# Attention steps in another order, and a 16-row key chunk laid out as 128 rows

### Which function is being tuned?

```python
# first block: keys are concat([meta (16), x (512)])
ret = retention(rq, rk, rv)              # 4 heads, dk 128, dv 256: (q k^T * decay) v, causal
diff = diff_attention(dq, dk, dv, lam)   # 8 heads: (softmax(q1 k1^T) - lam softmax(q2 k2^T)) v, causal
merged = g0 * (ret @ wb0) + g1 * (diff @ wb1) + g2 * (conv @ wb2)

# second block: 256 context tokens beside the 512
o_na = neighbourhood_attention(...)      # 8 heads of 64, one softmax over window + context
o_mla = softmax(q k^T * 96 ** -0.5) v    # 8 heads, 768 keys, rope on 32 of 96
y = g_na * (o_na @ w_o_na) + g_mla * (o_mla @ w_o_mla)
```

### Which lines change?

It has four parts.

- Retention and differential attention: the chunk of 16 keys is handled as 128 rows. The transposes and the scores take 128 columns, of which the last 112 belong to the next chunk; zeros written once (in the retention scores, and in the values of differential attention) make their share of the product nothing.
- Neighbourhood attention: on ScalarE the exponentials of the first tile come ahead of the second copy of the values, and the high part of the pair before comes later. VectorE takes the reciprocal of two columns and spreads it afterwards, and the low part of the pair before comes later.
- The start of MLA: VectorE turns the key and the first query before it splits three weight slices; one of two key copies comes later. TensorE gets a wait for the eviction of the first keys.
- MLA's heads: VectorE takes a reciprocal of one column and spreads it; the head's output step comes ahead of the gate's product. ScalarE splits the next slice first, then keeps half of the output, then does the sigmoid.

The changed lines, with a line around them:

```diff
@@ -530,10 +530,10 @@
-        def meta_pT(t, n):
-
-            a = P if t == 4 else 512 + P * t
-            return A[1][0:META, a:a + n]
+        def diff_pT_at(t, c):
+
+            a = P if (t, c) == (4, 0) else 512 + P * (c - t // 4)
+            return A[1][:, a:a + P]
@@ -884,7 +884,7 @@
                     w = ST_W[c]
-                    pe.matmul(A[c % 2][0:n, 0:w], rk[:, q0:q0 + n], rq[:, SEQ - w:SEQ],
+                    pe.matmul(A[c % 2][:, 0:w], rk[:, q0:q0 + P], rq[:, SEQ - w:SEQ],
                               start=True, stop=True).then_inc(r_sc, 1)
@@ -893,17 +893,17 @@
                         a = (t - 1) * RET_DV + half * P
-                        dst = A[1][0:n, half * P:half * P + P] if t == 0 else A[0][:, a:a + P]
-                        last = tr(dst, rvT[half][:, q0:q0 + n])
+                        dst = A[1][:, half * P:half * P + P] if t == 0 else A[0][:, a:a + P]
+                        last = tr(dst, rvT[half][:, q0:q0 + P])
                 last.then_inc(r_vt, 1)
...
                     for c in range(t, -1, -1):
-                        k0, kn = TILES[c]
+                        k0 = TILES[c][0]
                         a = ST_AT[c] + q0 - max(k0, META)
-                        last = pe.matmul(dst, rST[0:kn, a:a + n], rV[0:kn, c, :], start=(c == t), stop=(c == 0))
+                        last = pe.matmul(dst, rST[:, a:a + n], rV[:, c, :], start=(c == t), stop=(c == 0))
                 last.then_inc(r_pv, 1)
@@ -987,10 +987,9 @@
                     p = dL[t % 2][0]
-                    for c in range(t, 0, -1):
-                        tr(A[1][:, 512 + P * (c - 1):512 + P * (c - 1) + n],
-                           p[0:n, TILES[c][0]:TILES[c][0] + P], n)
-                    tr(meta_pT(t, n), p[0:n, 0:META], n).then_inc(d_tr, 1)
+                    for c in range(t, -1, -1):
+                        last = tr(diff_pT_at(t, c), p[0:n, TILES[c][0]:TILES[c][0] + P], n)
+                    last.then_inc(d_tr, 1)
@@ -998,8 +997,7 @@
                     for c in range(t, -1, -1):
-                        kn = TILES[c][1]
-                        last = pe.matmul(A[1][0:n, 256:384], dT[t % 2][0:kn, c, 0:n], dV[0:kn, c, :],
+                        last = pe.matmul(A[1][0:n, 256:384], dT[t % 2][:, c, 0:n], dV[:, c, :],
                                          start=(c == t), stop=(c == 0))
@@ -1430,6 +1428,7 @@
             unit(Count(U_MLA + 1), CKH, CKL, G2, kc=2)
+            pe.wait_ge(evicted[Count(U_MLA + 1).slot], val(Count(U_MLA + 1).turns() + 2))
             with pe.Fori(0, 3) as i:
@@ -1572,7 +1571,7 @@
                 act.activation(rV[:, 1:5, :], A[0][:, :].rearrange("p (t n) -> p t n", t=4), ACT.Copy)
-                act.activation(rV[0:META, 0, :], A[1][0:META, 0:RET_DV], ACT.Copy).then_inc(r_v, 1)
+                act.activation(rV[:, 0, :], A[1][:, 0:RET_DV], ACT.Copy).then_inc(r_v, 1)
                 for k in (4, 5):
@@ -1598,6 +1597,9 @@
+            act.activation(dV[:, 0, :], ident, ACT.Copy, scale=0.0)
+            act.drain()
+
             def diff_project(u, k, e):
@@ -1636,9 +1638,11 @@
                     act.wait_ge(d_tr, val(cnt(5 - t)))
-                    act.activation(dT[t % 2][0:META, 0, 0:n], meta_pT(t, n), ACT.Copy)
-                    act.activation(dT[t % 2][:, 1:t + 1, :],
-                                   A[1][:, 512:512 + P * t].rearrange("p (c n) -> p c n", n=P),
+                    c0 = t // 4
+                    if c0:
+                        act.activation(dT[t % 2][:, 0, :], diff_pT_at(t, 0), ACT.Copy)
+                    act.activation(dT[t % 2][:, c0:t + 1, :],
+                                   A[1][:, 512:512 + P * (t + 1 - c0)].rearrange("p (c n) -> p c n", n=P),
                                    ACT.Copy).then_inc(d_at, 1)
@@ -1935,12 +1939,13 @@
                     act.wait_ge(n_tab, 1)
-                for half, (c, n) in enumerate(((0, 5), (5, 4))):
+                def copy_v(half):
+                    c, n = ((0, 5), (5, 4))[half]
                     act.wait_ge(n_vt, val(turn(i, half + 1 + 2 * p, 4)))
...
                                    ACT.Copy).then_inc(n_v, 1)
-                if 2 * i + p:
-                    na_high(2 * i + p - 1)
+
+                copy_v(0)
                 for t in range(NT):
@@ -1950,9 +1955,13 @@
                     last.then_inc(n_exp, 1)
+                    if t == 0:
+                        copy_v(1)
                     act.wait_ge(n_tr, val(turn(i, t + 1 + NT * p, 2 * NT)))
...
                                    ACT.Copy).then_inc(n_at, 1)
+                    if t == 0 and 2 * i + p:
+                        na_high(2 * i + p - 1)
                     if t in (1, 2):
@@ -2034,19 +2043,19 @@
                         mla_high(t)
+                if isinstance(i, int):
+                    split(una + 2, kg)
+                else:
+                    split_turned(una + 2, kg)
+                act.wait_ge(k_pv, val(turn(i, 1 + e, 2)))
+                r, s = 64 * e, 64 * (1 - e)
+                act.activation(mx[r:r + VD, :], MLA_OT[s:s + VD, :], ACT.Copy).then_inc(k_oc, 1)
                 done(una)
...
                                bias=col_b[:, bass.ds(i * 2 + (48 + e), 1)]).then_inc(evicted[una.slot], 1)
-                act.wait_ge(k_pv, val(turn(i, 1 + e, 2)))
-                r, s = 64 * e, 64 * (1 - e)
-                act.activation(mx[r:r + VD, :], MLA_OT[s:s + VD, :], ACT.Copy).then_inc(k_oc, 1)
-                if isinstance(i, int):
-                    split(una + 2, kg)
-                else:
-                    split_turned(una + 2, kg)
                 split(una + 3, ko)
@@ -2247,6 +2256,8 @@
+            dve.memset(rST[:, 0:ST_W[0]], 0.0)
+            dve.drain()
             dve.wait_ge(decay_in, 16)
@@ -2778,19 +2789,24 @@
                     dve.drain()
-                    rec = dve.reciprocal(nrc[:, t, :].rearrange("p (e n) -> p e n", e=2),
-                                         nst[:, 6, :].unsqueeze(2).to_broadcast([P, 2, NA_HD]))
+                    dve.reciprocal(nst[:, 7, :], nst[:, 6, :])
+
+                def spread(t):
+                    dve.drain()
+                    rec = dve.tensor_copy(nrc[:, t, :].rearrange("p (e n) -> p e n", e=2),
+                                          nst[:, 7, :].unsqueeze(2).to_broadcast([P, 2, NA_HD]))
                     if t == NT - 1:
...
                 split(u + 4)
-                if c:
-                    na_low(c - 1)
                 for t in range(NT):
...
                         logits(t + 1)
+                    spread(t)
+                    if t == 0 and c:
+                        na_low(c - 1)
                     if t == 1:
@@ -2842,7 +2858,6 @@
                 dve.tensor_scalar(qsc[:, k, :], tok_rstd[:, 0:NT], sign * QK ** -0.5, None, ALU.mult)
-            split(Count(U_LORA + 10))
             dve.wait_ge(rope_in, 32)
@@ -2855,9 +2870,9 @@
             rotate(mkr[R, CTX:T2], mkr[QK:P, CTX:T2])
+            split(Count(U_LORA + 10))
             dve.drain()
-            for k in range(2):
-                dve.tensor_copy(mks[k][R, :], mkr[R, :])
+            dve.tensor_copy(mks[0][R, :], mkr[R, :])
@@ -2906,7 +2921,9 @@
                         k_ad, 1)
-                    rec = dve.reciprocal(mrc[:, t, :], mst[:, t % 2, 2:3].to_broadcast([P, P]))
+                    dve.reciprocal(mst[:, t % 2, 3:4], mst[:, t % 2, 2:3])
+                    dve.drain()
+                    rec = dve.tensor_copy(mrc[:, t, :], mst[:, t % 2, 3:4].to_broadcast([P, P]))
                     if t == NT - 1:
@@ -2927,6 +2944,7 @@
                     split_turned(una + 2, kg)
+                mla_out(i, e)
                 done(una + 1)
@@ -2938,15 +2956,14 @@
                     row_max(i, NT * (e + 1))
-                mla_out(i, e)
-                if more:
                     mla_v(i, 1 + e)
-            split_turned(Count(U_MLA + 2), 6)
-            split(Count(U_MLA + 3), 2)
             dve.drain().then_inc(k_o, 1)
             mla_turn(Count(U_MLA), 0)
+            split_turned(Count(U_MLA + 2), 6)
             row_max(0, 0)
+            split(Count(U_MLA + 3), 2)
+            dve.tensor_copy(mks[1][R, :], mkr[R, :])
             mla_v(0, 0)
...
                 for e in range(2):
```

### What did one profiled run look like?

One profiled execution on the slowest core, in us unless ns is written; L12 is line 12 of the kernel. 1 busy time (PEld: TensorE's weight loads), 2 busy tenths in 40 slices (PEclk: granted clock), 3 DMA queues, 4 the chain that ended last, 5 costly groups with the idle time before them and its releaser, 6 DMA issues.

```text
span 2918.1 us, 42679 instructions
## 1 busy us (share of the span) xinstructions
PE 2828.7 (97%) x14934; PEld 2320.0 (80%) x14934; DVE 1520.5 (52%) x2307; ACT 1168.5 (40%) x1817; POOL 36.3 (1%) x28
## 2 busy tenths in 40 slices
PE   8999999999999999999999999999999999899998
PEld 6778878779987788879998878887777778788887
DVE  3325455555564666567754484465456554433334
ACT  4323455432222332246643242345655543432223
POOL 0000000000000000000000000000000000000000
PEclk9999999999999999999999999989999999899999
DMA  4224221243343455536653333331111123133332
GB/s 116 72 65 130 81 57 56 67 137 114 117 139 113 124 154 162 166 108 180 179 162 94 94 92 95 94 93 51 51 43 47 42 55 97 53 92 94 94 94 87
DMA packets 504140, 288.81 MB, mean 99 GB/s; under 512 B 17593, under 2 KB 483978, under 8 KB 503898
## 3 DMA queue, kind: packets, MB, share of 16 engines
q1 hardware_dynamic: 504026, 287.33, 33.5%
HBM read 285.20 MB, written 2.10 MB: 98 GB/s over the span
## 4 chain that ended last, share of the span: by engine, by line
PE 82%; issue 8%; DVE 4%; ACT 3%; ACTq 1%; DVEq 1%; DMA 0%; POOL 0%; POOLq 0%; SPq 0%
PE unit_acc L801 72%; PE aux L785 3%; PE aux L1348 1%; PE aux L1002 1%; DVE w_lo L2128 1%; PE aux L975 1%; ACT w_hi L1473 1%; PE aux L822 1%; PE unit_acc L1371 1%; PE aux L928 1%; PE aux L1233 1%; PE unit_acc L1253 1%; ACT mla_p L2021 0%; DVE mla_stat L2882 0%; ACTq L1477 0%
## 5 line engine op out<-in xcount | busy, mean ns | idle before, releaser
L801 PE MATMUL unit_acc<-h_hi,w_hi 128*128 128x512 f32 (+1 forms) x2376 | 829.2, 373 | 16.5 <-DVE h_lo L2197 8.6
L801 PE MATMUL unit_acc<-h_lo,w_hi 128*128 128x512 f32 (+1 forms) x2376 | 808.5, 365 | 0.0
L801 PE MATMUL unit_acc<-h_hi,w_lo 128*128 128x512 f32 (+1 forms) x2376 | 807.1, 364 | 0.0
L2128 DVE TENSOR_TENSOR w_lo<-raw,w_hi 128x1024 fp32r<-128x1024 f32 (+2 forms) x409 | 486.0, 1188 | 483.3 <-ACT w_hi L1473 474.7
L1473 ACT ACTIVATE w_hi<-raw 128x1024 fp32r<-128x1024 f32 (+2 forms) x409 | 422.3, 1033 | 673.0 <-PE unit_acc L801 631.1
L801 PEld LDWEIGHTS unit_acc<-h_hi,w_hi 128*128 128x128 f32 x2376 | 425.7, 189 | 115.3 <-issue 23.3
L801 PEld LDWEIGHTS unit_acc<-h_hi,w_lo 128*128 128x128 f32 x2376 | 426.2, 189 | 76.5
L801 PEld LDWEIGHTS unit_acc<-h_lo,w_hi 128*128 128x128 f32 x2376 | 427.2, 190 | 69.9
L801 PE MATMUL unit_acc<-branch_hi,w_hi 128*128 128x512 f32 x448 | 177.6, 397 | 0.2 <-DVE w_lo L2128 0.2
L801 PE MATMUL unit_acc<-branch_lo,w_hi 128*128 128x512 f32 x448 | 177.0, 395 | 0.0
L801 PE MATMUL unit_acc<-branch_hi,w_lo 128*128 128x512 f32 x448 | 176.9, 395 | 0.0
(11 more groups left out here) (380 smaller groups left out, 3593.9 us busy)
## 6 DMA issues: line engine op xcount, KB each, us to landing
raw<-in_ffn_w_dram SPq DMA_DIRECT2D x180, 512.0 KB, 3.8
raw<-in_w_in_dram SPq DMA_DIRECT2D x142, 512.0 KB, 3.9
ada_raw<-in_w_ada_dram SPq DMA_DIRECT2D x72, 512.0 KB, 4.6
raw<-in_w_up_dram SPq DMA_DIRECT2D x32, 512.0 KB, 4.1
raw<-in_w_down_dram SPq DMA_DIRECT2D x32, 512.0 KB, 3.7
raw<-in_w_branch_dram SPq DMA_DIRECT2D x24, 512.0 KB, 3.8
raw<-in_ffn_w_dram SPq DMA_DIRECT2D x24, 384.0 KB, 3.2
raw<-in_w_out_dram SPq DMA_DIRECT2D x16, 512.0 KB, 3.6
```

The source lines that it names most:

```text
L801: last = pe.matmul(G[s][0:n, 512 * j:512 * j + m], w[:, k, 0:n], x[:, k, a:a + m], start=(k == 0 and i == 0), stop=(k == kc - 1 and i == 2))
L2128: dve.tensor_tensor(wl[s][:, 0:kc, :], raw[s][:, 0:kc, :], wh[s][:, 0:kc, :].bitcast(F32), ALU.subtract).then_inc(lo_split, 1)
```

### How long did it take before?

| quantity | value |
| --- | --- |
| time, median of 3 runs | 2921.24 us (2916.78 to 2922.61) |
| profiled execution | 2919.91 us, span 2918.1 us |
| TensorE busy | 2828.7 us, 97% of the span |
| VectorE busy | 1520.5 us, 52% |
| ScalarE busy | 1168.5 us, 40% |
| mean granted TensorE clock | 0.982 |
| TensorE's share of the chain that ended last | 82% |

### Did it help?

The kernel now needs 1.2% less time.

The kernel after took 2884.52 us (2884.12 to 2885.41, 4 runs), the kernel before 2921.93 us beside it: a ratio of 0.9876 with a 95% interval of 0.9859 to 0.9893, or 37 us less. The profiled execution has a span of 2882.3 us, 35.8 us less than before.

A forecast was written before the change was run, and what follows sets the result against it. TensorE, busy for 97% of the span, was taken to bound the kernel. Gains of 6 + 2.5 + 1.5 + 3 = 13 us gave a forecast of 2908 us, range 2897 to 2919.

The forecast's parts named there:

- the 16-row chunk: Matmuls with 16 weight rows, slower by mean time than with 128: 3.3 and 1.0 us, counted as 3 us gain.
- latent attention's heads: Nine TensorE waits adding up to 6.5 us; earlier output step and narrow reciprocal to give perhaps 1.5 us.
- the two other terms: Neighbourhood attention's waits for the exponentials, 6 us gain, and latent attention's start, about 2.5 us gain.
- The one copy fewer on ScalarE: In most differential attention steps, one ScalarE copy fewer, included in the 3 us gain without its own size.
- Neighbourhood attention: Four TensorE waits for the exponentials, 8.7 us; 6 us to go, as the second value copy must still land.
- The start of latent attention: TensorE's 5.0 us wait for the turned query: about 2.5 us to go, the new key eviction wait stays.
- The 3.4 us given for it: Loss from a granted clock of 0.83 over 20 us at latent attention's start; possibly saved, left out of the sum.
- The slower case: Splits and eviction wait late: latent attention's start idles 5 us longer, clock falls, four waits remain; about 2930 us; slower 0.09.

### Why was the prediction right in direction and wrong in size?

The main cause of the measured 37 us, about half of them, is the row count of the weights in 48 small products, those of the 16-key chunk with the values (16 in retention, 32 in differential attention): with 128 rows in place of 16 in these alone, and nothing else of the change, the kernel fell from 2920.73 to 2901.64 us. The prediction was 2908 us, from 2921 by 13 us, and the time came out at 2884.52 us, below its range. In the traces the 16-row chunk gave 17 us where 3 were counted, latent attention's heads 7.1 where 1.5 were, the two other terms came out close, and a higher clock in a stage that was not changed gave 2.3.

- **The 16-row chunk, counted at 3 us: the step that failed most.** The prediction took the difference of the mean record times of the products (331 against 279 ns, 426 against 394 ns), came to 4.3 us, and cut that for pipelining. The price does not stand in the product's own time. It stands between the instructions: in retention TensorE's weight load is idle for 0.33 us at each change between 128 and 16 rows, two changes for each product, which costs 0.39 to 0.42 us a product (7.73 to 6.06 us for a head's group of products). Retention with its merge fell by 5.7 us: four heads give 6.2 to 6.7, and TensorE's wait for VectorE behind the group grew from 1.5 to 2.4 us. Differential attention fell by 11.4 us over 32 products, 0.36 us each; its share is read from the stage's length, and its weight loads were not followed one by one. That makes 17 us, not 3. The prediction read the matmul rows only; the weight loads' rows of the kernel before have the idle time (5.3 us ahead of retention's 32 loads with 16 rows alone).
- **What of the layout did not matter.** With the 16-column transposes, the 16-column scores and the extra copies left in place and only the product's rows widened, differential attention took 215.5 us against 215.0. The one copy fewer on ScalarE, counted into the 3 us, is worth 0.5 us at most here.
- **Neighbourhood attention, counted at 6 us: right.** The wait for the exponentials of 8.7 us went and 1.5 us came back on the second value copy, as foreseen; the stage fell by 6.8 us, with TensorE's busy time the same (138.81 and 138.84 us). No run took this stage's change alone.
- **The start of latent attention, counted at 2.5 us: right.** The wait for the turned query of 5.0 us became one of 1.9 us, on the eviction of the first keys and values, and the stage fell by 2.7 us; this was read from the traces and not run alone. The granted clock in the 20 us around it rose from 0.83 to 0.91, which was named and left out of the sum. The 3.4 us given for it were too many, as 5 of the 20 us were TensorE's wait itself: in the first 5 us behind the wait the clock was 0.53 before and 0.66 after, about 0.7 us, which fall to the heads.
- **Latent attention's heads, counted at 1.5 us: the second miss.** They fell by 7.1 us, to 219.2. The prediction looked at VectorE's output step and reciprocal and let little go, as the row maximum stays behind the same split on VectorE. Neither earned it: with the long reciprocal back (942 ns, against 153 and 227 ns) the heads took 219.7 us, with the output step back 219.2 us. ScalarE's order, which the prediction passed over, is what counts, for VectorE's split waits in its turn for the high part from ScalarE. With the split of the next query weight first on ScalarE, that wait fell from 20.0 to 4.7 us, and TensorE's wait for the exponentials from 6.5 to 1.7 us. With ScalarE's old order put back into the kernel after, TensorE's waits were 16.3 us and the heads 250.0 us. ScalarE's copy of half of the output also moved ahead of the sigmoid, and the two moves were not run apart.
- **The last 24 us of the run with ScalarE's old order are only argued.** The kernel before has the same late split and needs 226.3 us for the heads. The run has VectorE's output step (684 and 686 ns) ahead of the next row maximum, behind the late split, where the kernel before has it behind the row maximum. By estimate that is 11 us for eight heads. TensorE's waits are 9.8 us longer than in the kernel before (16.3 against 6.5), ScalarE's for the row maximum 14.8 us (74.3 against 59.5), and the other 14 us are TensorE's busy time at the lower clock (233.7 against 219.8). That fits, but VectorE's order was not put back together with ScalarE's.
- **The slower case did not come.** The wait for the first keys' eviction replaced a longer one, and the clock there did not fall further.

### What carries over to other kernels?

Look for small matmuls whose weights have fewer rows than their neighbours', and price them by the idle time of the weight load around them, not by their own mean time. Either give them the rows of their neighbours, with zeros written once, or put them behind one another so that few changes are left. When a wait for a softmax is traced to one engine, follow that engine's own waits back a step before its long instructions are shortened: here 18 us of VectorE's time bought nothing, and a new order on ScalarE, with the split first, the 7 us.

### What did the runs show of the hardware that was not expected?

In retention's products a change between 96 and 128 weight rows was free, while 16, 32 and 64 rows left the weight load idle for 0.33 us at either end. The number of columns (16 against 128) had no such price: with 16-column transposes differential attention took 215.5 us, with 128-column ones 215.0.

Waits cost more than their length where the clock falls with them: with ScalarE's old order in the kernel after, 14.6 us more of waiting in latent attention's heads came with a granted clock of 0.92 in place of 0.99, and the stage grew by 31 us. The clock also moves in stages whose code is the same: the stretch from differential attention to the end of the first block took 721.0, 718.7 and 715.8 us in three kernels (before, after, and with the rows alone changed), with granted clocks of 0.98, 0.99 and 0.99 and an idle time of 9.4 to 9.6 us in each.
